# Differential attention on eight cores: prompt jobs moved to the front of a head, and the normalisation of each query group run while the next group is computed

### What is the reference?

```python
def diff_attention(q, k, v, lam):
    ...
    def one_block(qblk):
        s = jnp.einsum('bqhmd,bkhmd->bhmqk', qblk, k).astype(jnp.float32) * scale
        p = jax.nn.softmax(s, axis=-1)
        a = p[:, :, 0] - lam * p[:, :, 1]
        return jnp.einsum('bhqk,bkhe->bqhe', a.astype(v.dtype), v)
...
    o = diff_attention(q, k_all, v_all, lam)
    att = (rms_norm(o, g_subln) * (1.0 - lam_init)).reshape(B, T, D_ATT) * jax.nn.silu(g_att)
```

### Which lines change?

The order of the jobs in a head becomes 4, 5, 0, 1, 2, 3. The 20 tiles are handled in five groups of four (the two prompt jobs make the first), in buffers that alternate (`o_j`, `ss_j`, `vr_j`, `rs_j`, `att_b`). After the job that completes a group, VectorE takes its sums of squares; GpSimd forms the mean plus epsilon and raises it to the power -0.5, in place of the square root on ScalarE and the reciprocal on VectorE; VectorE scales the group by root and gate. TensorE transposes groups 0 to 3 at the fifteenth unit of the latent job that follows, and the copy and the store follow. Group 4 is scaled, transposed and copied during the query and key projections of the next head. The first product of a job waits for VectorE's copies bank by bank. The prompt projections come ahead of the values of the other core's queries, with other PSUM banks. The next head's cached keys are loaded after the gates are scaled, and the next head's weights after the last values are projected.

```diff
...
+JOBS = [4, 5, 0, 1, 2, 3]
+
+
 def units():
     out = []
-    for qg in range(4):
-        for kt in range(36):
-            out.append((qg, kt, 36, 512, qg * 4))
-    for s in range(2):
-        for kt in range(2):
-            out.append((4 + s, kt, 2, 256, 16 + 2 * s))
+    for p, job in enumerate(JOBS):
+        for kt in range(2 if job >= 4 else 36):
+            out.append((job, kt, 2 if job >= 4 else 36, 256 if job >= 4 else 512, p))
     return out
 
 UNITS = units()
+
+
+def units_before(p):
+    return 2 * p if p <= 2 else 4 + 36 * (p - 2)
+
+
+def banks_before(p):
+    return 2 * p if p <= 2 else 4 + 3 * (p - 2)
+
+
+def tiles_before(p):
+    return 2 * p if p <= 2 else 4 + 4 * (p - 2)
 
 def build_program():
...
-    o_all = sb("o_all", [20, 128], F32)
+    o_j = [sb("o_j%d" % i, [4, 128], F32) for i in range(2)]
     o1 = sb("o1", [4, 128], F32)
     osq = sb("osq", [4, 128], F32)
     rden = sb("rden", [8], F32)
     avs = sb("avs", [8, 129], F32)
-    ss_h = sb("ss_h", [20], F32)
-    rs_h = sb("rs_h", [20], F32)
-    att_b = sb("att_b", [20, 128], BF16)
+    ss_j = [sb("ss_j%d" % i, [4], F32) for i in range(2)]
+    vr_j = [sb("vr_j%d" % i, [4], F32) for i in range(2)]
+    rs_j = [sb("rs_j%d" % i, [4], F32) for i in range(2)]
+    nhalf = sb("nhalf", [4], F32)
+    att_b = [sb("att_b%d" % i, [4, 128], BF16) for i in range(2)]
     mixo = [sb("mixo%d" % i, [512], BF16) for i in range(2)]
 
...
-                for g in range(5):
-                    e.wait_ge(s_v_mixo, 5 * h + g + 1)
-                    e.dma_start(out=mix_d[h * 128:(h + 1) * 128, g * 512:(g + 1) * 512], in_=mixo[g % 2]).then_inc(s_d_mix[g % 2], 16)
-            e.wait_ge(s_d_mix[0], 16 * 3 * NH)
-            e.wait_ge(s_d_mix[1], 16 * 2 * NH)
+                for b in range(5):
+                    n = 5 * h + b
+                    t0 = T_OWN if b == 0 else (b - 1) * 512
+                    e.wait_ge(s_v_mixo, n + 1)
+                    e.dma_start(out=mix_d[h * 128:(h + 1) * 128, t0:t0 + 512], in_=mixo[n % 2]).then_inc(s_d_mix[n % 2], 16)
+            e.wait_ge(s_d_mix[0], 16 * 20)
+            e.wait_ge(s_d_mix[1], 16 * 20)
             border(e, 2)
             for j in range(NJ):
...
                     e.dma_start(out=sinT, in_=rope_ssin).then_inc(s_d_sin, 16)
             border(e, 1)
-            def load_cache(h):
+            def load_cache_k(h):
                 if h > 0:
                     e.wait_ge(s_pe_ck, h)
                 e.dma_start(out=ckb, in_=ck_v[:, :, h * 128:(h + 1) * 128], max_dma_last_dim=4096).then_inc(s_d_ck, 16)
+
+            def load_cache_v(h):
                 if h > 0:
                     e.wait_ge(s_pe_AV, NU * h)
                 e.dma_start(out=vh[:, 0:4, 0:128], in_=cv_v[:, :, h * 128:(h + 1) * 128], max_dma_last_dim=4096).then_inc(s_d_cv, 16)
...
                 e.dma_start(out=nk_v[:, :, h * 128:(h + 1) * 128], in_=nk_st).then_inc(s_d_nk, 16)
                 e.dma_start(out=nv_v[:, :, h * 128:(h + 1) * 128], in_=nv_st).then_inc(s_d_nv, 16)
+            def sub_rstd(h, b):
+                n = 5 * h + b
+                sl = n % 2
+                e.wait_ge(s_v_ss, n + 1)
+                if n >= 2:
+                    e.wait_ge(s_p_rs, n - 1)
+                e.tensor_scalar(vr_j[sl], ss_j[sl], 1.0 / 128, EPS, ALU.mult, ALU.add).then_inc(s_p_vr, 1)
+                if n >= 2:
+                    e.wait_ge(s_v_att, 4 * (n - 1))
+                e.wait_ge(s_p_vr, n + 1)
+                e.tensor_tensor(rs_j[sl], vr_j[sl], nhalf, ALU.pow).then_inc(s_p_rs, 1)
+
             def gate_scale(h):
                 e.wait_ge(s_v_gt, 8 * (h + 1))
                 e.wait_ge(s_v_pg, 4 * (h + 1))
...
             e.memset(vh[:, :, 128:130], 1.0).then_inc(s_p_ones, 1)
             e.memset(vp[:, :, 128:130], 1.0).then_inc(s_p_ones, 1)
+            e.memset(nhalf, -0.5).then_inc(s_p_half, 1)
+            e.wait_ge(s_p_half, 1)
+            load_cache_k(0)
             for h in range(NH):
-                load_cache(h)
+                load_cache_v(h)
                 for gi in range(12):
                     rope_add(h, gi)
                 store_new_kv(h)
                 if h + 1 < NH:
-                    e.wait_ge(s_pe_pt, 4 * (h + 1))
+                    e.wait_ge(s_pe_v, 12 * (h + 1))
                     e.dma_start(out=wA, in_=watt_v[h + 1], max_dma_last_dim=4096).then_inc(s_d_wA, 16)
                 gate_scale(h)
+                if h + 1 < NH:
+                    load_cache_k(h + 1)
+                for b in range(5):
+                    sub_rstd(h, b)
             e.wait_ge(s_d_nk, 16 * NH)
             e.wait_ge(s_d_nv, 16 * NH)
             border(e, 2)
...
                 x.then_inc(s_pe_v, 1)
             def project_v_other(h, vi):
-                pb = (3, 0, 1, 3)[vi]
-                if vi < 3:
-                    e.wait_ge(s_v_gt, 8 * h + 6 + vi)
+                pb = (3, 0, 3, 0)[vi]
+                if vi == 0:
+                    e.wait_ge(s_a_pq, h + 1)
+                elif vi == 1:
+                    e.wait_ge(s_v_pk, h + 1)
                 else:
-                    e.wait_ge(s_a_vo, 4 * h + 1)
+                    e.wait_ge(s_a_vo, 4 * h + vi - 1)
                 for ii in range(4):
                     i = 16 + vi * 4 + ii
                     for kc in range(8):
...
                 x.then_inc(s_pe_v, 1)
             def project_prompt_qk(h):
-                e.wait_ge(s_a_vo, 4 * h + 2)
+                e.wait_ge(s_v_gt, 8 * h + 6)
                 for kc in range(8):
-                    x = mm(bank(0), wA[:, kc, 0:128], hT[:, kc, T_S:T_S + T_P], kc == 0, kc == 7)
+                    x = mm(bank(3), wA[:, kc, 0:128], hT[:, kc, T_S:T_S + T_P], kc == 0, kc == 7)
                 x.then_inc(s_pe_pq, 1)
-                e.wait_ge(s_a_vo, 4 * h + 3)
+                e.wait_ge(s_v_gt, 8 * h + 7)
                 for kc in range(8):
-                    x = mm(bank(1), wA[:, kc, 128:256], hT[:, kc, T_S:T_S + T_P], kc == 0, kc == 7)
+                    x = mm(bank(0), wA[:, kc, 128:256], hT[:, kc, T_S:T_S + T_P], kc == 0, kc == 7)
                 x.then_inc(s_pe_pq, 1)
             def project_prompt_tile(h, i):
-                pb = 2 + i % 2
+                pb = 2 - i % 2
                 if i == 0:
                     e.wait_ge(s_v_rt2, 12 * (h + 1))
                 elif i == 1:
-                    e.wait_ge(s_a_vo, 4 * h + 4)
+                    e.wait_ge(s_v_gt, 8 * h + 8)
                 else:
                     e.wait_ge(s_v_pg, 4 * h + i - 1)
                 for kc in range(8):
...
                 x.then_inc(s_pe_pt, 1)
             def scores(h, u):
-                job, kt, nkt, nq, o0 = UNITS[u]
+                job, kt, nkt, nq, p = UNITS[u]
                 if u == 0:
-                    e.wait_ge(s_v_pk, h + 1)
-                    e.wait_ge(s_a_pq, h + 1)
-                elif u == 1:
+                    e.wait_ge(s_a_vo, 4 * (h + 1))
                     e.wait_ge(s_v_pg, 4 * (h + 1))
-                else:
+                elif u >= 2:
                     e.wait_ge(s_a_E, NU * h + u - 1)
                 if u == 0:
                     e.wait_ge(s_v_kc, h + 1)
...
                     x = mm(bank(2 * (u % 2) + m)[:, 0:nq], kt_ap(job, kt)[m * 64:(m + 1) * 64, :], q_ap(job)[m * 64:(m + 1) * 64, :], True, True)
                 x.then_inc(s_pe_S, 1)
+            def avs_taken(h, p, b):
+
+                for q in range(p - 1, -1, -1):
+                    if b < 2 or JOBS[q] < 4:
+                        return 16 * h + banks_before(q) + b + 1
+                return 16 * (h - 1) + banks_before(5) + b + 1 if h > 0 else 0
+
             def values(h, u):
-                job, kt, nkt, nq, o0 = UNITS[u]
+                job, kt, nkt, nq, p = UNITS[u]
                 nqs = nq // 128
                 e.wait_ge(s_a_E, NU * h + u + 1)
                 if u == 0:
                     e.wait_ge(s_p_ones, 2)
                     e.wait_ge(s_d_cv, 16 * (h + 1))
                     e.wait_ge(s_v_vc, 8 * (h + 1))
-                if kt == 0 and (h > 0 or job > 0):
-                    e.wait_ge(s_v_avs, 16 * h + (3 * job if job <= 4 else 14))
                 for m in range(2):
                     for qs in range(nqs):
                         r = m * nqs + qs
+                        if kt == 0 and r % 3 == 0 and avs_taken(h, p, r // 3) > 0:
+                            e.wait_ge(s_v_avs, avs_taken(h, p, r // 3))
                         x = mm(region(r), Et[u % 3][:, m, qs * 128:(qs + 1) * 128], v_ap(job, kt), kt == 0 and r % 3 == 0, kt == nkt - 1, True)
                 x.then_inc(s_pe_AV, 1)
-            def mix_transposes(h, g):
-                e.wait_ge(s_v_att, 20 * h + 4 * g + 4)
-                if g >= 1:
-                    e.wait_ge(s_v_mixo, 5 * h + g)
+            def mix_transposes(h, b):
+                n = 5 * h + b
+                e.wait_ge(s_v_att, 4 * n + 4)
+                if n >= 1:
```

(131 more changed lines are left out.)

### What did one profiled run look like?

How to read it: one execution, slowest core, us unless ns; L and a number is a source line. 1 busy time by engine, 2 the same in 40 slices (tenths; PEclk the granted TensorE clock), 3 DMA queues, 4 the chain that set the end, 5 groups by cost and what they waited for, 6 DMA issues and landing times.

```text
span 3093.8 us, 51530 instructions; the slowest of 8 cores (3077.5 to 3093.8 us)
## 1 busy us (share of the span) xinstructions
PE 2263.1 (73%) x17957; PEld 1315.8 (43%) x18032; DVE 1049.9 (34%) x2116; ACT 1800.5 (58%) x2347; POOL 467.8 (15%) x374
## 2 busy tenths in 40 slices
PE   5469969969969969969979879745555455546298
PEld 5346536636636646645545546412122122212043
DVE  0532142042051051050151140226545654664311
ACT  1525946946937928928929829725655564565211
POOL 1012012011021021021021020012222211221133
PEclk9679989989989989989989989866677677767599
DMA  6821001001001001001001000020000000000577
GB/s 169 276 66 24 2 11 24 2 11 24 2 11 24 2 11 23 2 11 24 2 11 24 3 10 9 1 36 16 2 14 16 11 6 16 16 4 6 104 191 190
DMA packets 98280, 108.50 MB, mean 35 GB/s; under 512 B 54000, under 2 KB 80880, under 8 KB 97520
## 3 DMA queue, kind: packets, MB, share of 16 engines
q0 software_dynamic: 35584, 51.42, 8.0%
q1 hardware_dynamic: 62448, 53.78, 6.2%
HBM read 98.91 MB, written 26.23 MB: 40 GB/s over the span
## 4 chain that ended last, share of the span: by engine, by line
PE 43%; ACT 27%; DVE 12%; issue 11%; DMA 5%; ACTq 1%; DVEq 1%; POOL 0%; another core or an unknown queue 0%; SPq 0%; POOLq 0%
PE ps_s L512 24%; ACT Et L786 21%; PE ps_av L512 16%; PE ps_t L512 2%; ACT L786 2%; ACT A L786 2%; DMA wa<-w_ada 1%; DVE att_b L1058 1%; DMA mt<-mix_d 1%; DVE I L1123 1%; DMA wO<-w_out 1%; ACT xn L800 1%; DVE u L1102 1%; DVE osq L1050 1%; DVE ss_h L1052 1%
## 5 line engine op out<-in xcount | busy, mean ns | idle before, releaser
L786 ACT ACTIVATE Et<-ps_s 128x1024 bf16<-128x1024 f32 (+1 forms) x1184 | 1080.2, 1097 | 42.8 <-PE ps_s L512 40.2
L512 PE MATMUL ps_av<-vh,Et 128*128 128x129 bf16 x9216 | 721.7, 221 | 33.7 <-ACT Et L786 28.3
L512 PEld LDWEIGHTS ps_av<-vh,Et 128*128 128x128 bf16 x9216 | 523.3, 98 | 294.1 <-issue 292.2
L512 PE MATMUL ps_s<-qT,kT 64*128 64x512 bf16 x2304 | 451.4, 380 | 14.1 <-DVE gatt L1014 11.2
L1030 DVE COPY avs<-ps_av 128x387 f32<-128x387 f32 (+2 forms) x128 | 55.7, 487 | 1005.5 <-PE ps_av L512 1003.8
L786 ACT ACT_TABLE_LOAD x133 | 170.6, 1283 | 322.8 <-DVE ss_h L1052 108.8
L512 PE MATMUL ps_av<-hT,wL 128*128 128x512 bf16 x437 | 143.9, 483 | 165.9 <-DVE sg L1183 164.4
L786 ACT ACTIVATE qb<-ps_s 128x512 bf16<-128x512 f32 x96 | 57.3, 597 | 277.6 <-PE ps_s L512 277.6
L512 PE MATMUL ps_s<-hT,wA 128*128 128x512 bf16 x864 | 216.5, 395 | 3.1 <-issue 1.8
L512 PE MATMUL ps_s<-wA,hT 128*128 128x256 bf16 (+2 forms) x2304 | 214.7, 255 | 3.0 <-DVE gatt L1014 3.0
L470 POOL TENSOR_TENSOR M<-A 128x512 f32<-128x512 f32 x112 | 124.9, 1115 | 597.8 <-ACT A L786 597.8
(11 more groups left out here) (138 smaller groups left out, 2555.7 us busy)
## 6 DMA issues: line engine op xcount, KB each, us to landing
xt<-xs SPq DMA_DIRECT2D x32, 512.0 KB, 5.2
wa<-w_ada POOLq DMA_DIRECT2D x12, 1024.0 KB, 6.4
mt<-mix_d SPq DMA_DIRECT2D x20, 512.0 KB, 7.2
wA<-w_att POOLq DMA_DIRECT2D x8, 1024.0 KB, 11.8
xr<-xs SPq DMA_DIRECT2D x16, 512.0 KB, 5.2
y_s<-yt POOLq DMA_DIRECT2D x16, 512.0 KB, 5.9
mix_d<-mixo SPq DMA_DIRECT2D x40, 128.0 KB, 1.7
mix_d<-lru_b SPq DMA_DIRECT2D x40, 128.0 KB, 1.7
```

The source lines that it names most:

```text
L512: return e.matmul(out, lhsT=lhsT, rhs=rhs, start=start, stop=stop, skip_group_check=skip)
L786: return e.activation(out=out, in_=in_, func=func, scale=scale, bias=bias)
```

### How long did it take before?

| | |
|---|---|
| time, median of 3 runs | 3093.64 us (3090.59 to 3094.24) |
| profiled execution | 3095.37 us, span of its slowest core 3093.8 us |
| spans of the eight cores | 3077.5 to 3093.8 us |
| busy: TensorE, ScalarE, VectorE, GpSimd | 2263.1, 1800.5, 1049.9, 467.8 us |
| chain that ended last, by engine | PE 43%, ACT 27%, DVE 12%, issue 11%, DMA 5% |

### Did it help?

The edit saved 5.4% of the run time.

| | before | after |
|---|---|---|
| time | 3093.64 us | 2927.35 us |
| ratio | 1 | 0.9464 (95% interval 0.9437 to 0.9492) |
| profiled execution, spans of the eight cores | 3077.5 to 3093.8 us | 2912.7 to 2925.5 us |
| busy on the slowest core (4 before, 2 after): TensorE, ScalarE, VectorE, GpSimd | 2263.1, 1800.5, 1049.9, 467.8 us | 2271.8, 1785.3, 1070.5, 517.1 us |

The kernel is 166 us faster with almost the same busy times: what went is idle time.

A forecast was written before the change was run, and what follows sets the result against it. TensorE and ScalarE together bound a head's inside, one chain the passage between heads. Cutting 32.5 us to 10, with small additions and credits, saves 23 us at seven boundaries and some 20 at the last, about 181: 2912 us, range 2880 to 2950.

The forecast's parts named there:

- a small credit: Root moved off ScalarE: missing table loads, with bank-by-bank waits and the projections' new order, give back about 3 us per head.
- the chain with its cold restart: Between heads: 30.8 us from copies to first projection plus some 1.7 us for slow first matmuls, about 32.5 us.
- the new boundary: Between heads after the change: prompt units, cache transposes, two projections and a stall, 10 us in place of about 32.5.
- the prompt jobs at the front: Front of a head's units: the prompt units come back there, at 5 to 6 us as before.
- The stall: Next head's projections: TensorE waits about 3 us after two projections while VectorE finishes four tiles, squares and sums.
- its own terms: Stall at the boundary: VectorE half of 8.5 us plus 1.4 us, against TensorE's 0.58 us transposes and 3 to 4 us projections.
- transposes among the units: Among a head's units: four groups of transposes at 0.58 us each add 2.3 us.
- credits: Within a head: bank-by-bank waits, the projections' new order and missing table loads give back about 3 us, an estimate.
- the forecast had 23: Each of seven boundaries between heads: a net saving of 23 us.
- 20 for the last: Last boundary, which keeps its tail: a saving of some 20 us.
- The strongest way to the other side: Busy stretches: TensorE without pauses at 0.50 for some 25 us more per head, about 3100 us; chance of slower 0.03.

### Why was the prediction right, and where its sum was off?

**The main cause.** Between two heads the kernel before ran one chain: finish the last jobs, squares and sums, root, twenty scalings, five transposes and copies, 30.8 us from the copies of the last latent job to the next head's first projection, with TensorE mostly idle (busy for 5.26 of 26 us) and its clock at 0.50. The change takes that chain off the path; only the prompt jobs, 5.9 us of it, come back elsewhere. With all of it put back at the end of the head, and the rest of the change kept (prompts first, power on GpSimd, waits bank by bank, new order of the projections), the kernel took 3089.58 us, 0.9969 of the kernel before: 162 of the 166 us were gone again. The other parts without it are worth next to nothing on balance.

**How it splits.** With only the last group's scaling, transposes and copy back ahead of the next head's projections the kernel took 2985.69 us. Taken back in this order, some 58 us come from letting the last group run behind the next head's projections, and the other 104 from doing four groups among the units, where VectorE and GpSimd had time.

**Separate groups need a root that stays off ScalarE.** The prediction counted the power on GpSimd as a small credit, for table loads that go. With the root on ScalarE again, once per group, the kernel took 3080.50 us: 153 us of the gain were lost. A root among exponentials brings two table loads, 2.8 us together with the root; TensorE runs out of work for 2.90 us, behind most of the roots its clock falls to 0.50, and up to four units at 1.52 us in place of 0.92 follow. Whether VectorE could take the root as well as GpSimd was not run. The Trainium skill, "ScalarE: Activation LUTs", section "Table sets: the hidden batching unit", says that an exponential and a root lie in different sets, so that going from one to the other takes a table load each time. The trace agrees: one load stands ahead of each root among the units and one behind it. The section's figure of about 2.7 us for each does not hold here: a load took 1.28 us, and two loads and the root together 2.8 us.

**The boundary was sized right.** The prediction put the chain with its cold restart at 32.5 us and the new boundary at 10 us, 5.5 of it for the prompt jobs at the front: without these, 28 us less. Measured, from the last job's copies to the next head's own values, 56.8 us became 28.6: 28.2 us less. The stall that it gave as about 3 us, while VectorE finishes four tiles, is 2.98 us, but in this the sum had luck: its own terms, 5.7 us of VectorE against some 4 us of TensorE, leave 1 to 2 us. The rest is work that it had not named, VectorE's copy of the cached keys and its first rotary product (0.41 and 0.68 us at 426.37 and 426.70 us in the changed kernel).

**The mis-sized term is the prompt jobs at the front of a head.** For the rest of a head the prediction had 5.5 us for these jobs, as they had taken before, and 2.3 us for transposes among the units, less 3 us for waits bank by bank, the projections' new order and missing table loads: 4.8 us more in all. Measured in head 1 were 6.9 us more. The stretch up to the copies of the first latent job, which now holds the prompt jobs and one group of transposes too, took 7.4 us more, 42.25 in place of 34.82; the other three latent jobs together took 1.1 us less, although each holds a group of transposes; the projections took 0.5 us more. So transposes and credits came to 0.6 us less, about the 0.7 forecast, and the prompt jobs cost about 2 us more than was counted. What the forecast left out is a low clock: the four prompt units give TensorE little to do, its clock falls at about 484 us in head 1, and the first latent units run at half clock for 10 us. With nineteen unused matmuls a head placed there the clock stayed at 1.00, the same stretch took 40.4 us, 5.6 more than before the change, and the kernel took 2916.12 us, 11 us less than the changed one: most of the 15 us that lie between forecast (2912 us) and result. The prediction had looked at the clock only where the idle time went away, not where the short jobs went.

**Two errors that offset each other in part.** On core 4, from the fourth latent job's copies in the first head to those in the last (414.43 to 1992.51 us before, 420.90 to 1854.78 after), each of the seven passages with the head behind it became 20.6 us shorter, where the forecast had 23. The start of the first head and the end of the last gave 25.5 us together, where it had 20 for the last; why the end gave more was not looked into.

**A smaller part, worth about 5 us.** GpSimd's scaling of the gates now coincides with VectorE's finishing of the first prompt job, and a product that takes 0.23 us takes 1.80 (1.33 to 2.11 us in seven of the eight heads). With the gates scaled later it took 0.23 us in every head. The kernel then took 2921.87 us in the profiled run; the intervals of the two ratios overlap, but on the chip's faster die (four of its eight cores) the slowest core took 2916.9 to 2919.7 us in every run, against 2922.5 to 2924.4 in the changed kernel. The Trainium skill, "SBUF — State Buffer", section "Who interferes with whom", says that VectorE's `tensor_scalar` can enter a mode that needs the port pair which it shares with GpSimd, and that whoever issues first then blocks the other for its whole instruction; the trace agrees, since GpSimd's instruction began first and ended at 487.46, and the product ended at 487.50. Which mode the product ran in no trace here shows.

**The strongest way to the other side** was a clock that falls in the busy stretches for want of pauses. It did not: on core 4 the clock stayed at 1.00 in the last three latent jobs of every head. It fell where there was too little work, not too much: at the front of the units in all eight heads, and in two of the seven passages, for 3.4 us each.

### What carries over to other kernels?

A chain of small operations at the end of a loop is worth its whole length as long as the bounding engine waits for it, however small its busy time is; run each group's part under the next group's work, and let the last part run under the next iteration's first matmuls. Before a small function is put among the instructions of a bounding engine, look at what it brings along: here a root of 0.21 us brought 2.6 us of table loads and up to 2.4 us lost to a low clock, and an idle engine did it in 1.2 us unseen. Short jobs at the head of a stage cost twice, by their own waits and by the clock that the next long job starts with.

### What did the runs show of the hardware that was not expected?

- A pause of TensorE of 2.90 us among full units, with the root on ScalarE, went with a clock of 0.50 for 3.4 or 6.8 us in 30 of 32 cases on one core (four units at half clock from 336.07 us in the one shown). The stall of 2.98 us between two projections in the changed kernel was followed by full speed in five of seven passages on core 4 (eight matmuls in 1.89 us at 427.53) and by 3.4 us at 0.50 in the other two (eight matmuls in 2.58 us at 1452.17).
- Without such a pause (the longest shown is 1.75 us), the front of the units, where TensorE was busy for 9.31 of 13 us, had a granted clock of 0.61; with matmuls of no use added, 12.17 of 13 us, it was 1.00, and the kernel got faster by 11 us for more work.
- A power of 128x4 numbers takes GpSimd 1.01 us, five times the 0.19 us of a multiplication and addition of the same size.
- VectorE's four scalings took 2.54 in place of 1.14 us where GpSimd added two tiles at the same moment (at 428.50 us; 2.54 to 2.70 us in all seven passages between heads).
